# One more weight piece of the first expert loaded outside the ring, and the gathered tokens laid out by expert

## The edit

Piece u1 of the first expert no longer goes through the ring: three quarters of it go to the part of `xsT` that belongs to the twelve later experts, one quarter to the row of `gates` that the residual has used; it is issued after the logits, in front of d1. So the ring holds three pieces of the first expert and three of the second before the loop. For this `xsT` is laid out by expert (expert, feature tile, token), and the buffers of this stage, the memory's and the short convolution's stand elsewhere in `arena`.

```diff
-STATIC = {"g0": ("spare", "p_buf"), "d1": ("hT", "s_buf", "pT_buf")}
+STATIC = {"g0": ("spare", "p_buf"), "u1": ("xs_rest", "gate_row"), "d1": ("hT", "s_buf", "pT_buf")}
...
-        hmT = [view(4608, 8, S), view(9984, 8, S)]
+        hmT = [view(2560, 8, S)] * 2
...
-        xsT = view(4352, 8, NE2 * CAPACITY)
...
+        XS_AT = 7936
+        xsT = view(XS_AT, NE2, 8, CAPACITY)
...
+        xs_flat = view(XS_AT, NE2 * 8 * CAPACITY)
+
+        def by_expert(b):
+            return b.rearrange("p (e s) -> p e s", s=CAPACITY)
...
-                    v.tensor_scalar(xsT[:, k, 0:CUT], now_bank(k), scale_col(l, 2, k), shift_col(l, 3, k), ALU.mult, ALU.add)\
+                    v.tensor_scalar(xsT[:, 0:NOW, k, :], by_expert(now_bank(k)), scale_col(l, 2, k), shift_col(l, 3, k), ALU.mult, ALU.add)\
...
-                v.tensor_copy(xs_now[b], xsT[:, :, bass.ds(e * CAPACITY, CAPACITY)]).then_inc(moe_x, 1)
+                v.tensor_copy(xs_now[b].rearrange("p k s -> p (k s)"), xs_flat[:, bass.ds(e * (8 * CAPACITY), 8 * CAPACITY)]).then_inc(moe_x, 1)
...
-                v.tensor_scalar(xsT[:, k, CUT:N_EXPERTS * CAPACITY], rest_bank(k), scale_col(l, 2, k), shift_col(l, 3, k), ALU.mult, ALU.add)\
+                v.tensor_scalar(xsT[:, NOW:N_EXPERTS, k, :], by_expert(rest_bank(k)), scale_col(l, 2, k), shift_col(l, 3, k), ALU.mult, ALU.add)\
...
-        homes_of = {"spare": spare[:, :], "p_buf": flat_p, ...
+        homes_of = {"xs_rest": view(XS_AT + 8 * CUT, 3 * D), "gate_row": gates[:, 0, :], "spare": spare[:, :], "p_buf": flat_p, ...
...
                 if c == 5:
                     waits(sp, (pe_s, f"moe{l}.logits"))
+                    load_first(sp, l, "u1")
                     load_first(sp, l, "d1")
```

More of the change, by code:

```diff
@@ L1271, in loaded2 @@
             eng.wait_ge(s_side2[name], 16 * times)
-        ctx_raw = view(2560, 2, D)
-        ctxT = view(4608, 8, S)
-        mem_raw = [view(2560, 2, D), view(6656, 2, D)]
-        hmT = [view(4608, 8, S), view(9984, 8, S)]
+        ctx_raw = view(4608, 2, D)
+        ctxT = view(2560, 8, S)
+        mem_raw = [view(4608, 2, D), view(8448, 2, D)]
+        hmT = [view(2560, 8, S)] * 2
         mkv = [view(13320 + 1024 * l, 2, 512) for l in range(2)]
@@ L1602, in program @@
         NE2 = N_EXPERTS + 2
-        onehot_g = view(2048, 2, NE2 * CAPACITY)
-        onehot_w = view(3200, 2, NE2 * CAPACITY)
-        xsT = view(4352, 8, NE2 * CAPACITY)
[L1606 to L1612, removed]
+        hidT = [view(2048 + 256 * i, 2, P) for i in range(2)]
+        scatter = [view(2560 + 256 * i, 2, P) for i in range(2)]
+        sg = [view(3072 + 256 * i, 256) for i in range(2)]
+        hid = [view(3584 + 256 * i, 256) for i in range(2)]
+        ys = [view(4096 + 256 * i, 256) for i in range(2)]
+        onehot_g = view(4608, 2, NE2 * CAPACITY)
+        onehot_w = view(5760, 2, NE2 * CAPACITY)
+        xs_now = [view(6912 + 256 * i, 8, CAPACITY) for i in range(2)]
+        gw_now = [view(7424 + 256 * i, 2, P) for i in range(2)]
+        XS_AT = 7936
+        xsT = view(XS_AT, NE2, 8, CAPACITY)
         affT = [arena[0:N_EXPERTS, 12800 + 256 * i:13056 + 256 * i] for i in range(2)]
@@ L1698, in moe_pool @@
             for a in (onehot_w, xsT, onehot_g):
-                g.memset(a[:, :, N_EXPERTS * CAPACITY:], 0.0).then_inc(*pool_s.signals(*([f"{tag}.pads"] if a is onehot_g else [])))
+                g.memset(xsT[:, N_EXPERTS:] if a is xsT else a[:, :, N_EXPERTS * CAPACITY:], 0.0).then_inc(*pool_s.signals(*([f"{tag}.pads"] if a is onehot_g else [])))
         def moe_dve(l):
@@ L1836, in moe_act @@
                 for k in (2 * p, 2 * p + 1):
-                    a.activation(xsT[:, k, 0:CUT], now_bank(k), ACT.Identity, bias=shift_col(l, 3, k), scale=scale_col(l, 2, k))\
+                    a.activation(xsT[:, 0:NOW, k, :], by_expert(now_bank(k)), ACT.Identity, bias=shift_col(l, 3, k), scale=scale_col(l, 2, k))\
                         .then_inc(*act_s.signals(*([f"{tag}.now{p}"] if k % 2 else [])))
@@ L1852, in moe_act @@
                 a.wait_ge(*pe_s.after(f"{tag}.xs{k}"))
-                a.activation(xsT[:, k, CUT:N_EXPERTS * CAPACITY], rest_bank(k), ACT.Identity, bias=shift_col(l, 3, k), scale=scale_col(l, 2, k))\
+                a.activation(xsT[:, NOW:N_EXPERTS, k, :], by_expert(rest_bank(k)), ACT.Identity, bias=shift_col(l, 3, k), scale=scale_col(l, 2, k))\
                     .then_inc(*act_s.signals(f"{tag}.xsT{k}"))
@@ L1863, in mem_kv_act @@
             a.activation(mkv[l][:, t, :], bank[2 - logits_bank(l) + t][:, :], ACT.Copy, scale=mem_root[:, t:t + 1]).then_inc(*act_s.signals(f"memkv{l}.free{t}"))
-        homes_of = {"spare": spare[:, :], "p_buf": flat_p, "hT": hT[:, :, :].rearrange("p k s -> p (k s)"), "s_buf": flat_s,
+        homes_of = {"xs_rest": view(XS_AT + 8 * CUT, 3 * D), "gate_row": gates[:, 0, :], "spare": spare[:, :], "p_buf": flat_p, "hT": hT[:, :, :].rearrange("p k s -> p (k s)"), "s_buf": flat_s,
                     "pT_buf": pT_buf[:, :, :].rearrange("p a b -> p (a b)")}
@@ L2019, in moe_pe @@
                 lend(b, (dve_s, f"{tag}.x{b}"))
[L2022 to L2025, removed]
+        sc_c = [view(4608 + 256 * i, S) for i in range(2)]
+        sc_z = [view(5120 + 258 * i, S + 2) for i in range(2)]
+        sc_y = [view(5760 + 256 * i, S) for i in range(2)]
+        scT = view(6400, 8, S)
         hs_items = feature_items(xn, hT, 8, scale=lambda k: scale_col(1, 0, k), shift=lambda k: shift_col(1, 0, k))
```

## What the kernel has to compute

```python
def ec_moe(h, w_r, w_gate, w_up, w_down):
    ...
    cap = max(1, EC_CAPACITY * n // N_EXPERTS)      # 32
    aff = jax.nn.softmax(jnp.einsum("bnd,de->bne", h, w_r).astype(jnp.float32), axis=-1)
    gates, idx = lax.top_k(jnp.swapaxes(aff, 1, 2), cap)
    ...
    xs = h[bidx, idx]
    hid = jax.nn.silu(jnp.einsum("becd,edf->becf", xs, w_gate)) * jnp.einsum("becd,edf->becf", xs, w_up)
    ys = jnp.einsum("becf,efd->becd", hid, w_down) * gates[..., None].astype(h.dtype)
    return jnp.zeros_like(h).at[bidx, idx].add(ys)
# per layer, in second_block:
h = h + m[:, :, 5] * ec_moe(modulate(rms_norm_2(h, norm2_g[i]), m[:, :, 3], m[:, :, 4]), *moe)
```

## Where the time went without the edit

| | before |
|---|---|
| time, median of 3 (lowest to highest) | 2365.65 us (2361.34 to 2374.15) |
| the profiled execution: its time / its span | 2356.49 us / 2354.7 us |
| busy TensorE / VectorE / ScalarE / GpSimd | 84% / 26% / 12% / 6% |
| DMA over the span | 634.47 MB, 269 GB/s |
| chain that ended last | PE 62%, DMA 35% |
| of it, the ring waiting for `moe_w_down` | 33% |
| an expert's matmuls (L1975, L1991) wait for ring transfers | 117.1 + 80.3 us, as the releasers of most of their idle time |

### Profiler output for the unedited kernel

How to read it: one execution, slowest core, us unless ns; L and a number is a source line. 1 busy time by engine, 2 the same in 40 slices (tenths; PEclk the granted TensorE clock), 3 DMA queues, 4 the chain that set the end, 5 groups by cost and what they waited for, 6 DMA issues and landing times.

```text
span 2354.7 us, 30246 instructions
## 1 busy us (share of the span) xinstructions
PE 1968.1 (84%) x12597; PEld 1159.5 (49%) x12597; DVE 605.3 (26%) x1723; ACT 285.4 (12%) x717; POOL 131.7 (6%) x179
## 2 busy tenths in 40 slices
PE   7999999898666665599876655669999999999999
PEld 3444547365322222387532222224568854558874
DVE  1333336822100000122210000003624521343430
ACT  1023501231000000010200000001410000220000
POOL 0100004600000000000000000002200000010000
PEclk9999999899987888899997788889989999999999
DMA  9567443948999999986699999999225435324430
GB/s 358 199 234 256 155 171 125 376 165 337 426 426 426 426 426 426 400 242 225 262 426 426 426 426 427 427 425 354 72 75 165 155 125 178 108 72 143 154 114 18
DMA packets 191150, 634.47 MB, mean 269 GB/s; under 512 B 6497, under 2 KB 90609, under 8 KB 158552
## 3 DMA queue, kind: packets, MB, share of 16 engines
q1 hardware_dynamic: 186624, 623.78, 68.4%
q0 software_dynamic: 1504, 5.83, 0.7%
q10 hardware_dynamic: 2936, 3.66, 0.5%
HBM read 632.15 MB, written 1.09 MB: 269 GB/s over the span
## 4 chain that ended last, share of the span: by engine, by line
PE 62%; DMA 35%; DVE 1%; ACT 1%; issue 1%; POOL 0%; SPq 0%; DVEq 0%; ACTq 0%; POOLq 0%
DMA ring<-in_moe_w_down 33%; PE bank L627 17%; PE bank L642 16%; PE bank L2471 6%; PE bank L1991 4%; PE bank L966 3%; PE bank L722 2%; DMA ring<-in_ada_w 1%; PE bank L713 1%; PE bank L688 1%; PE bank L917 1%; PE bank L1893 1%; PE bank L551 1%; PE bank L2427 1%; PE bank L1975 1%; PE bank L2731 1%
## 5 line engine op out<-in xcount | busy, mean ns | idle before, releaser
L1975 PE MATMUL bank<-ring,arena 128*32 128x256 f32 x4032 | 304.0, 457 | 186.2 <-DMA ring<-in_moe_w_up 117.1
L627 PE MATMUL bank<-ring,hT 128*128 128x512 f32 (+2 forms) x768 | 323.4, 579 | 5.8 <-DVE hT L575 3.2
L1975 PEld LDWEIGHTS bank<-ring,arena 128*32 128x32 f32 x4032 | 140.4, 127 | 337.2 <-DMA ring<-in_moe_w_up 149.8
L642 PE MATMUL bank<-xn,ring 128*128 128x256 f32 x1280 | 276.6, 379 | 0.0
L642 PEld LDWEIGHTS bank<-xn,ring 128*128 128x128 f32 x1280 | 243.3, 190 | 33.0
L1991 PE MATMUL bank<-ring,arena 128*32 128x256 f32 x1984 | 161.5, 482 | 91.0 <-DMA ring<-in_moe_w_down 80.3
L627 PEld LDWEIGHTS bank<-ring,hT 128*128 128x128 f32 x768 | 144.9, 191 | 171.5 <-issue 168.8
L1991 PEld LDWEIGHTS bank<-ring,arena 128*32 128x32 f32 x1984 | 72.8, 133 | 166.9 <-DMA ring<-in_moe_w_down 96.5
L2471 PE MATMUL bank<-ring,arena 128*128 128x512 f32 x352 | 151.6, 592 | 0.0
L1784 DVE TENSOR_TENSOR arena<-arena,bank 128x256 f32<-128x256 f32 x32 | 13.5, 421 | 492.9 <-ACT arena L1845 492.9
L642 PE MATMUL bank<-hT,ring 128*128 128x256 f32 x512 | 112.7, 383 | 1.3 <-ACT arena L1320 1.3
(11 more groups left out here) (400 smaller groups left out, 1808.0 us busy)
## 6 DMA issues: line engine op xcount, KB each, us to landing
ring<-in_moe_w_up SPq DMA_DIRECT2D x64, 2048.0 KB, 26.2
ring<-in_moe_w_gate SPq DMA_DIRECT2D x62, 2048.0 KB, 26.5
ring<-in_moe_w_down SPq DMA_DIRECT2D x62, 2048.0 KB, 26.3
ring<-in_ada_w SPq DMA_DIRECT2D x24, 2048.0 KB, 10.3
ring<-in_w_up SPq DMA_DIRECT2D x44, 1024.0 KB, 7.7
ring<-in_w_in SPq DMA_DIRECT2D x11, 2048.0 KB, 16.9
ring<-in_w_down SPq DMA_DIRECT2D x10, 2048.0 KB, 7.7
ring<-in_w_out SPq DMA_DIRECT2D x6, 2048.0 KB, 22.3
```

Source lines behind the costliest of these rows:

```text
L627: ins = t_.matmul(bank[b][:, 0:n], lhsT(k)[:, P * t:P * t + P], w[:, k, c0:c0 + n], start=(k == 0), stop=(k == kt - 1))
L642: ins = t_.matmul(bank[b][:, 256 * (j % 2):256 * (j % 2) + 256], w[:, k, P * j:P * j + P], rhs[:, k, :], start=(k == 0), stop=(k == 7), sk ...
L1975: ins = t_.matmul(bank[4][32 * j:32 * j + 32, at:at + 256], xs_now[b][:, 4 * (c % 2) + k, :], w(k)[:, 256 * j:256 * j + 256], start=(c % 2 ...
```

## Forecast, written ahead of the run

The prediction took both expert layers to be bound by the weight stream, not TensorE. One piece less behind the hole saves 4.9 us per layer: 2365.65 - 9.8 = about 2356 us, range 2349 to 2364.

## Timing with the edit

Faster: a run takes 0.57% less time than it did.

The changed kernel takes 2349.56 us (median of 12 runs, 2342.20 to 2357.83); beside it the kernel before took 2362.35 us (12 runs). The ratio is 0.9943, 95% interval 0.9929 to 0.9958, or 9.9 to 16.8 us less. The profiled execution after took 2352.14 us, its span is 2350.3 us (before 2356.49 and 2354.7).

A forecast was written before the change was run, and what follows sets the result against it.

The forecast's parts named there:

- The expert layers are bound by the stream: Both expert layers: the weight stream at 425 GB/s, not TensorE, sets the end, when the last byte lands.
- The hole of about 8 us holds a whole piece: Before each layer's first expert: DMA stands empty about 8 us; one 2048 KB piece, 4.9 us, fits in.
- One piece is worth 4.9 us per layer: Stream from 549.51 us on: later ring transfers come one piece earlier, saving 4.9 us per layer.
- The layout by expert adds nothing to the path: Evictions into the layout have the same elements; the copy per expert becomes contiguous, with slack behind it: nothing added.
- Landing 4 MB during the routing holds up its chain: Routing's small operations delayed, the 549.51 us transfer 10 us later per layer: 2376 us; slower by over 0.5% given 0.05.
- The sum: Both expert layers: 2 x 4.9 = 9.8 us less, 0.4%, giving about 2356 us.
- the 0.65 for a change within 0.5%: Whole kernel: chance 0.65 that its time stays within 0.5%, against 0.30 for faster by over 0.5%.
- The starting point: Whole kernel before the change: 2365.65 us, from which the forecast took off 9.8 us.

The follow-up runs named there:

- the layout alone: The changed kernel with u1 put back into the ring, keeping the layout by expert and new arena places: 2363.14 us, ratio 1.0003 against the kernel before.

## Looking back

### Why the prediction held in its mechanism and missed in size

The main cause of the measured outcome: before the first expert of each layer the DMA stood empty for almost 9 us, because the next ring slot was still held by the projection of the memory. SyncE's waits for that projection's matmuls (L1893), in the kernel before (us in all, times, longest):

```profile
SPq L2825 <- PE bank L1893: 28.7, 2, 14.3
```

The change loads one 2048 KB piece into that hole, so the stream that sets the end of the layer carries one piece less, 4.9 us in each layer: about 9.8 of the 12.8 us measured. Issued behind the hole instead, the same piece in the same place gave no gain (ratio 1.0011). With the piece never loaded, in the old layout, the gain was the same: in one series of runs 2350.83 us against 2350.93 us for the change and 2362.37 us for the kernel before.

- **The expert layers are bound by the stream, right.** From where the stream opens to the last piece's matmuls, the first layer took 442.2 us before and 437.2 us after, at 425 and 424 GB/s. Waits of TensorE that appear or vanish on the way do not count: the wait of 2.96 us in the second expert went, and a wait of 3.51 us in the first expert, when the piece came late, left the stretch at 442.6 us.
- **The hole of about 8 us holds a whole piece, right.** In the 10 us up to the ring transfer that ends the hole, the DMA share by halves went from 0.26 and 0.00 to 0.99 and 0.27 in the first layer, and from 0.21 and 0.00 to 1.01 and 0.17 in the second. By these shares some 4 us per layer are still empty.
- **One piece is worth 4.9 us per layer, right for the stream.** With three kernels that stream the piece behind the hole against three that do not, the means of this stretch differ by 4.95 us in the first layer and 4.93 us in the second.
- **The layout by expert adds nothing to the path, right as far as the runs can tell.** Alone it gave a ratio of 1.0003 (0.9986 to 1.0020).
- **"Landing 4 MB during the routing holds up its chain", the way to slower, did not come.** From the first issue that the logits release to the ring transfer that ends the hole it was 15.64 us before (533.87 to 549.51) and 15.63 us after (537.51 to 553.14).
- **The sum, "2 x 4.9 = 9.8 us", and with it the 0.65 for a change within 0.5%: this step failed.** Measured were 12.8 us between the medians (ratio 0.9943, interval 9.9 to 16.8 us), and 11.4 us (interval 8 to 16 us) when the two kernels were run once more. The sum lacked a term behind the last landing, which it put at nothing without a reason: it ended a layer with that landing, but the last piece's matmuls come after it, and they took longer at the lower granted clock (0.50 before, 1.00 after). In the first layer they took 3.3 to 3.5 us in all three profiles of kernels that stream the piece behind the hole (the one before, the layout alone, the piece issued late), and 1.93 us in all three of kernels that do not (two of the change, one with the piece never loaded); to the combining matmuls that is 1.5 us on average. In the second layer the two groups do not differ. So the profiles account for 9.8 + 1.5 = 11.3 us, or 0.48%. Each profile is of one execution; whether the 1.5 us come in the others too is not shown. The remaining 1.5 us of the 12.8 are not accounted for. They lie inside the interval. The 9.8 us of the sum lie just outside it, at 9.9 us, and inside that of the repeated runs, so the times alone hardly prove that the sum was too small; the rows at the end of the first layer show the missing term.
- **The starting point was off as well.** 9.8 us were taken from 2365.65 us, a median of three runs; twelve runs gave 2362.35 us. Of the 6.3 us between 2365.65 - 9.8 = 2355.85 us and 2349.56 us, 3.3 us are this, and 3.0 us are the sum. So that the time came out inside the range of 2349 to 2364 us, close to its lower end, says little for the sum. The gain of 0.57% is taken against the kernel before in the same runs, where only the 3.0 us count: with 0.4% forecast and a bound at 0.5%, about 2 us decided between the two.

The Trainium skill, "DMA: Bandwidth & Descriptors", section "Where 436 GB/s comes from", says that for transfers between HBM and SBUF the HBM side, about 358 GB/s per core, is what binds; an estimate by that page makes the piece 5.9 us. This trace does not agree: in this kernel, which runs on one core, the stream held 424 to 426 GB/s from 570 to 980 us, and the piece was worth 4.9 us. The measurement decides. The Trainium skill, "HBM Reference", section "Specifications (TRN2)", puts a core that streams alone at about 425 GB/s. With that the trace agrees.

### What to carry to other kernels

Where a weight stream sets the end of a stage, look for the stretch before it in which the DMA share is 0.00, and for what holds the next transfer there; a piece loaded into that hole was worth its own transfer time here, as the hole was longer than the transfer. Its home was a buffer that is dead from the hole until the piece is used. When and not where it was loaded is what counted: the same buffer filled 15.6 us later gave nothing. Waits of the engine that follows the stream are no measure of such a gain; measure from the point where the stream opens to its last landing, and take the work behind that landing as a term of its own.

### What the hardware showed that was not expected

The work behind the last landing has two prices. The windows of the kernel before over the end of the first layer (length, busy time of PE, PEld, DVE, ACT and POOL, granted clock, DMA share, GB/s):

```profile
987.00:989.00 2.00, 1.92 (x32) 0.94 (x32) 0.00 (x0) 0.03 (x1) 0.00 (x0) 1.00 0.98 410
989.00:991.70 2.70, 0.02 (x3) 0.00 (x0) 0.00 (x0) 0.00 (x0) 0.00 (x0) 0.98 1.06 346
991.70:994.00 2.30, 2.26 (x24) 1.12 (x28) 0.00 (x0) 0.00 (x0) 0.00 (x0) 0.50 1.20 290
```

and of the changed kernel:

```profile
987.40:988.90 1.50, 1.50 (x16) 0.48 (x8) 0.00 (x0) 0.00 (x0) 0.00 (x0) 0.50 1.03 373
988.90:990.30 1.40, 0.01 (x1) 0.00 (x0) 0.00 (x0) 0.00 (x0) 0.00 (x0) 0.94 1.09 302
990.30:992.30 2.00, 1.93 (x32) 0.94 (x32) 0.00 (x0) 0.00 (x0) 0.00 (x0) 1.00 1.18 290
```

The granted clock of the last piece's matmuls was 0.50 (1.2 GHz) before and 1.00 (2.4 GHz) after. Before, TensorE had run the piece ahead of it at 1.00 and then stood for 2.7 us; after, it had run that piece at 0.50 and then stood for 1.4 us. While TensorE follows this stream, the level so changes from piece to piece. The Trainium skill, "TensorE: Matmul & The Clock Gate", section "What's actually happening", has a table of two states of the clock, 1.2 and 2.4 GHz. This trace agrees: 0.50 and 1.00 in the two windows of the last piece. At the twelve layer ends of the six profiles, the last piece took 3.15 to 3.52 us in the five cases where TensorE had stood 2.1 to 2.9 us before it, and 1.93 us in the seven where it had stood 0.5 to 1.8 us. This is no rule for other pieces: one of the changed kernel, at 970.57 us, took 1.93 us after a stand of 2.87 us. In the first layer the last piece took 1.93 us in all three kernels with one piece less behind the hole and 3.30 us or more in all three with it; why the waits fall so is not explained, and no run here took it apart.
